# Summing the squares of x block by block, and a GroupNorm split by head, in a hybrid decoder layer on eight cores

### What does this kernel compute?

```python
h = modulate(rms_norm(x, norm_ffn1[l]), sh1, sc1)
x = x + g1[:, None, :] * (0.5 * swiglu(h, ffn1_w13[l], ffn1_w2[l]))      # D_FF = 2816

h = modulate(rms_norm(x, norm_mix[l]), sh2, sc2)
q, k, v, g, u, a_r, a_p = jnp.split(h @ w_in[l], split_pts, axis=-1)     # width 9216
ret = head_group_norm(retention_chunkwise(rope(q), rope(k) * 256**-0.5, v), ret_gn_w[l])
y_r = (silu(g) * ret) @ w_ret_branch[l]
y_p = causal_multiscale_pool(u, pool_lin[l], pool_scale[l]) @ w_pool_branch[l]
x = x + g2[:, None, :] * ((sigmoid(a_r) * y_r + sigmoid(a_p) * y_p) @ w_out[l])

h = modulate(rms_norm(x, norm_ffn2[l]), sh3, sc3)
x = x + g3[:, None, :] * (0.5 * swiglu(h, ffn2_w13[l], ffn2_w2[l]))
return rms_norm(x, norm_final)

# retention, per chunk of 128 positions and head (4 heads, DK 256, DV 512):
inner = (qi @ ki.T * inner_decay) @ vi
cross = (qi * q_decay) @ state
state = chunk_decay * state + (ki * k_decay).T @ vi
# head_group_norm: (y - mean) * rsqrt(var + EPS) over the 512 values of a head
```

### Which lines change?

The squares of x and the matmuls that sum them leave `rms_mod` and move to each place where a block of x is written: the transposition of x, the end of the first FFN, the output projection of the mixer. The second FFN does not get them. `rsd` and `tmpn` move to another part of SBUF, and a second buffer of squares, `sq2`, is used by the output projection. In the retention, mean, variance, root, reciprocal and bias of GroupNorm become small operations of each head, the normalisation of head h - 1 is placed behind the statistics of head h, and the state update moves ahead of the transposes and gating.

```diff
-    rsd = sb(N0, (512,), F32)
-    tmpn = [sb(N0 + 2048, (512,), F32), sb(N0 + 4096, (512,), F32)]
+    st6h = [sb(N0 + h * 512, (6,), F32) for h in range(4)]
+    mvh = [sb(N0 + 2048 + h * 512, (2,), F32) for h in range(4)]
+    sc3 = [sb(N0 + 4096 + h * 512, (3,), F32) for h in range(4)]
...
+    sq2 = ar(8 * KB, (8, 512), BF16)
+    rsd = ar(34 * KB, (512,), F32)
+    tmpn = [ar(36 * KB, (512,), F32), ar(38 * KB, (512,), F32)]
...
+    sqsel = [sq]
+
+    def x_updated(dc):
+        K.act(sqsel[0][dc, :], xT[dc, :], AF.Square)
+        K.mm(P[7].f(), onesb.all(), sqsel[0][dc, :], dc == 0, dc == 7)
+
     def rms_mod(n, b):
-        for dc in range(8):
-            K.act(sq[dc, :], xT[dc, :], AF.Square)
-        for dc in range(8):
-            K.mm(P[7].f(), onesb.all(), sq[dc, :], dc == 0, dc == 7)
         K.act(rsd.all(), P[7].f(), AF.Sqrt, bias=EPS)
...
             K.stt("dve", xT[ds, :], po.f(), Gsc[n, b, ds:ds + 1], xT[ds, :], ALU.mult, ALU.add)
+            if l == 0:
+                sqsel[0] = sq
+                x_updated(ds)
...
+            def gn_tail(h, pos_=pos_):
+                K.recip(sc3[h][1:2], sc3[h][0:1])
+                K.stt("dve", sc3[h][2:3], mvh[h][0:1], -1.0, sc3[h][1:2], ALU.mult, ALU.mult)
+                K.act(on_t[h, :], pos_[h].f(), AF.Identity, scale=sc3[h][1:2], bias=sc3[h][2:3])
             for h in range(4):
-                K.add("dve", (lambda e, h=h, pp=pos_[h]: e.bn_stats(out=st6[h, :].ap, in_=pp.f().ap)), [pos_[h].f()], [st6[h, :]])
-                K.add("dve", (lambda e, h=h: e.bn_aggr(out=mv[h, :].ap, in_=st6[h, :].ap)), [st6[h, :]], [mv[h, :]])
-            K.act(sq4.all(), Ref(mv.full[:, :, 1], mv.all().gr), AF.Sqrt, bias=EPS)
-            K.recip(rs4.all(), sq4.all())
-            K.stt("dve", nb4.all(), Ref(mv.full[:, :, 0], mv.all().gr), -1.0, rs4.all(), ALU.mult, ALU.mult)
-            for h in range(4):
-                K.act(on_t[h, :], pos_[h].f(), AF.Identity, scale=rs4[h:h + 1], bias=nb4[h:h + 1])
+                K.add("dve", (lambda e, h=h, pp=pos_[h]: e.bn_stats(out=st6h[h].all().ap, in_=pp.f().ap)), [pos_[h].f()], [st6h[h].all()])
+                K.add("dve", (lambda e, h=h: e.bn_aggr(out=mvh[h].all().ap, in_=st6h[h].all().ap)), [st6h[h].all()], [mvh[h].all()])
+                K.act(sc3[h][0:1], mvh[h][1:2], AF.Sqrt, bias=EPS)
+                if h >= 1:
+                    gn_tail(h - 1)
+            gn_tail(3)
+            for h in range(4):
+                for dc in range(2):
+                    pu = ps_next()
+                    K.mm(pu.f(), kd[h * 256 + dc * 128:h * 256 + (dc + 1) * 128], v_tok[c, h * 512:(h + 1) * 512], True, True)
+                    K.stt("dve", stF[h, dc, :], stF[h, dc, :], cdec[h], pu.f(), ALU.mult, ALU.add)
+                    K.copy("act", stB[h, dc, :], stF[h, dc, :])
             for h in range(4):
                 pg = ps_next()
...
-            for h in range(4):
-                for dc in range(2):
-                    pu = ps_next()
-                    K.mm(pu.f(), kd[h * 256 + dc * 128:h * 256 + (dc + 1) * 128], v_tok[c, h * 512:(h + 1) * 512], True, True)
-                    K.stt("dve", stF[h, dc, :], stF[h, dc, :], cdec[h], pu.f(), ALU.mult, ALU.add)
-                    K.copy("act", stB[h, dc, :], stF[h, dc, :])
...
                 K.stt("dve", xT[ds, :], p.f(), Gsc[1, b, ds:ds + 1], xT[ds, :], ALU.mult, ALU.add)
+                sqsel[0] = sq2
+                x_updated(ds)
...
             K.copy("act" if dc % 2 else "dve", xT[dc, :], p.f())
+            sqsel[0] = sq
+            x_updated(dc)
```

More of the change, by code:

```diff
@@ L597, in mixer @@
                     K.mm(po.f(), qd[2 * h + dc, :], stB[h, dc, :], False, dc == 1)
-            if sub < 4:
-                break
+            def gn_tail(h, pos_=pos_):
+                K.recip(sc3[h][1:2], sc3[h][0:1])
+                K.stt("dve", sc3[h][2:3], mvh[h][0:1], -1.0, sc3[h][1:2], ALU.mult, ALU.mult)
+                K.act(on_t[h, :], pos_[h].f(), AF.Identity, scale=sc3[h][1:2], bias=sc3[h][2:3])
             for h in range(4):
-                K.add("dve", (lambda e, h=h, pp=pos_[h]: e.bn_stats(out=st6[h, :].ap, in_=pp.f().ap)), [pos_[h].f()], [st6[h, :]])
-                K.add("dve", (lambda e, h=h: e.bn_aggr(out=mv[h, :].ap, in_=st6[h, :].ap)), [st6[h, :]], [mv[h, :]])
-            K.act(sq4.all(), Ref(mv.full[:, :, 1], mv.all().gr), AF.Sqrt, bias=EPS)
-            K.recip(rs4.all(), sq4.all())
-            K.stt("dve", nb4.all(), Ref(mv.full[:, :, 0], mv.all().gr), -1.0, rs4.all(), ALU.mult, ALU.mult)
-            if sub < 5:
-                break
-            for h in range(4):
-                K.act(on_t[h, :], pos_[h].f(), AF.Identity, scale=rs4[h:h + 1], bias=nb4[h:h + 1])
-            if sub < 6:
-                break
+                K.add("dve", (lambda e, h=h, pp=pos_[h]: e.bn_stats(out=st6h[h].all().ap, in_=pp.f().ap)), [pos_[h].f()], [st6h[h].all()])
[4 more added lines that the diff above has]
+            gn_tail(3)
+            for h in range(4):
+                for dc in range(2):
[3 more added lines that the diff above has]
+                    K.copy("act", stB[h, dc, :], stF[h, dc, :])
             for h in range(4):
@@ L619, in mixer @@
                           ALU.mult, ALU.mult)
-            if sub < 7:
-                break
-            for h in range(4):
-                for dc in range(2):
-                    pu = ps_next()
-                    K.mm(pu.f(), kd[h * 256 + dc * 128:h * 256 + (dc + 1) * 128], v_tok[c, h * 512:(h + 1) * 512], True, True)
-                    K.stt("dve", stF[h, dc, :], stF[h, dc, :], cdec[h], pu.f(), ALU.mult, ALU.add)
-                    K.copy("act", stB[h, dc, :], stF[h, dc, :])
         if mlim[0] < 3:
```

### Where does the old version spend its time?

The page is one execution under the profiler, slowest core; times in us unless marked ns, Lnnn a source line. Parts: engine busy times, 40 slices in busy tenths (PEclk is TensorE's granted clock), DMA queues, the critical chain, the costliest instruction groups (busy, mean ns, idle before and its releaser), DMA issues.

```text
span 5601.6 us, 55053 instructions; the slowest of 8 cores (5527.9 to 5601.6 us)
## 1 busy us (share of the span) xinstructions
PE 4259.3 (76%) x18754; PEld 2015.8 (36%) x18754; DVE 1317.1 (24%) x2314; ACT 1197.0 (21%) x1947; POOL 810.8 (14%) x628
## 2 busy tenths in 40 slices
PE   5740049778877889778977898798868897789778
PEld 5740013334333333333433433333323333334333
DVE  0000002411133222422241214212242224122412
ACT  0000011311222122322132223212222223221321
POOL 0011112020021102020202002200211020201020
PEclk9975567789888989888988998898979898889889
DMA  9999983132422334133323332233313331333132
GB/s 189 178 161 105 103 113 112 59 119 94 157 102 72 134 124 141 64 118 121 132 71 113 132 124 91 84 127 140 128 57 134 124 134 64 120 122 133 69 109 102
DMA packets 227133, 640.49 MB, mean 114 GB/s; under 512 B 56224, under 2 KB 133168, under 8 KB 177328
## 3 DMA queue, kind: packets, MB, share of 16 engines
q1 hardware_dynamic: 103568, 574.57, 29.8%
q0 software_dynamic: 123296, 62.40, 11.2%
HBM read 682.53 MB, written 79.17 MB: 136 GB/s over the span
## 4 chain that ended last, share of the span: by engine, by line
PE 65%; issue 16%; DVE 8%; POOL 7%; ACT 4%; DVEq 0%; ACTq 0%; POOLq 0%
PE ps L197 64%; POOL arena L212 5%; DVE arena L215 4%; ACT arena L208 3%; PE ps L201 2%; DVE arena L232 2%; DVE arena L212 1%; DVE arena L601 1%; POOL s L410 1%; ACT L208 0%; DVE arena L602 0%; POOL s_in L410 0%; DVEq L272 0%; ACTq L272 0%; ACT arena L228 0%
## 5 line engine op out<-in xcount | busy, mean ns | idle before, releaser
L197 PE MATMUL ps<-arena 128*128 128x512 bf16 (+1 forms) x17472 | 4087.5, 394 | 1096.1 <-ACT arena L208 705.9
L197 PEld LDWEIGHTS ps<-arena 128*128 128x128 bf16 (+1 forms) x17472 | 1882.4, 116 | 3275.5 <-issue 1668.3
L212 POOL TENSOR_TENSOR arena<-arena 128x512 bf16<-128x512 f32 (+7 forms) x512 | 707.4, 1402 | 3296.7 <-DVE arena L232 2204.4
L208 ACT ACTIVATE arena<-ps 128x512 f32<-128x512 f32 (+2 forms) x697 | 413.3, 596 | 1613.5 <-PE ps L197 1246.4
L212 DVE TENSOR_TENSOR arena<-ps,arena 128x512 f32<-128x512 f32 (+2 forms) x450 | 312.1, 723 | 1429.0 <-PE ps L197 1425.4
L212 DVE TENSOR_TENSOR arena<-arena,ps 128x512 bf16<-128x512 f32 x352 | 242.2, 688 | 1592.3 <-PE ps L197 1592.3
L208 ACT ACTIVATE arena<-arena 128x512 bf16<-128x512 f32 (+1 forms) x448 | 277.7, 644 | 1287.3 <-POOL arena L212 593.4
L215 DVE SCALAR_TENSOR_TENSOR arena<-ps,arena 128x128 bf16<-128x128 bf16 (+1 forms) x768 | 324.6, 478 | 655.5 <-PE ps L197 565.5
L201 PE MATMUL ps<-arena 128*128 128x128 bf16 (+1 forms) x1282 | 183.1, 298 | 231.5 <-ACT arena L208 127.9
L201 PEld LDWEIGHTS ps<-arena 128*128 128x128 bf16 (+1 forms) x1282 | 135.3, 140 | 295.4 <-issue 291.4
L228 ACT COPY arena<-ps 128x512 f32<-128x512 f32 x96 | 55.5, 585 | 644.0 <-PE ps L201 341.1
(11 more groups left out here) (16 smaller groups left out, 91.0 us busy)
## 6 DMA issues: line engine op xcount, KB each, us to landing
arena<-s SPq DMA_DIRECT2D x176, 1024.0 KB, 5.0
arena<-s_in SPq DMA_DIRECT2D x144, 1024.0 KB, 4.8
arena<-s SPq DMA_DIRECT2D x128, 704.0 KB, 4.2
arena<-ada_w SPq DMA_DIRECT2D x18, 2048.0 KB, 20.8
arena<-s_r SPq DMA_DIRECT2D x32, 1024.0 KB, 4.8
s<-ffn_w POOLq DMA_DIRECT2D x44, 512.0 KB, 65.6
s_in<-w_in POOLq DMA_DIRECT2D x18, 1024.0 KB, 94.0
arena<-x SPq DMA_DIRECT2D x32, 512.0 KB, 6.8
```

Of the source, the lines that this page charges most:

```text
L197: return self.add("pe", lambda e: e.matmul(out.ap, lhsT=lhsT.ap, rhs=rhs.ap, start=start, stop=stop), rd, [out])
L208: return e.activation(out=out.ap, in_=in_.ap, func=func, bias=self._a(bias), scale=self._a(scale), **kw)
L212: return self.add(eng, lambda e: e.tensor_tensor(out=out.ap, in0=a.ap, in1=b.ap, op=op), [a, b], [out])
```

### How long did it take before?

| | us |
|---|---|
| time, median of 2 runs | 5770.53 |
| the two runs | 5609.65 and 5931.4 |
| the profiled execution's own time | 5603.14 |
| its span, slowest core (fastest) | 5601.6 (5527.9) |
| TensorE busy | 4259.3 (76%) |
| VectorE busy | 1317.1 (24%) |
| ScalarE busy | 1197.0 (21%) |
| GpSimd busy | 810.8 (14%) |
| chain that ended last | TensorE 65%, issue 16%, VectorE 8%, GpSimd 7%, ScalarE 4% |

### What was expected?

TensorE, running its queue in order, was taken as the bound. (13.4 + 12 + 13 - 2) x 8 tiles = +291 us on 5603 to 5610 gave 5,900 us, range 5,790 to 6,040; chance of slower 0.93.

### Did it help?

New time over old: 1.055, so slower.

The changed kernel is slower: the ratio of its time to that of the kernel before is 1.055, with a 95% interval from 1.0507 to 1.0593. The medians of all runs are 5,913.7 us (11 runs, the lowest 5,862.8) and 5,563.5 us (10 runs, the lowest 5,554.4). The ratio leaves out runs in which the cores of one die or of both were held at a lower clock; in the others, called undisturbed here, the difference is about 305 us. The profiled execution of the changed kernel took 5,872.2 us.

What follows compares the result with a forecast made beforehand.

Steps and rivals of the forecast that it cites:

- three losses: Per tile: end of the first FFN +13.4 us, output projection +12 us, transposition of x +13 us.
- one gain: Retention: state updates fill TensorE while GroupNorm runs, -0.6 us a chunk, -2 us a tile.
- this mechanism: Where x is written: in-order TensorE must wait for VectorE's update and ScalarE's square at every block, 1.7 us a wait.
- a way to end near 5,650 us: Strongest way to end not slower: retention chunks, 20 us each, shed 8 us, and fewer waits are exposed than counted.
- First FFN: End of the first FFN: seven more waits, 11.9 us, and seven summing matmuls of 0.22 us, 1.5: +13.4 us a tile.
- Output projection: Output projection: the same seven waits as the first FFN, less 1.3 us regained: +12 us a tile.
- The 1.3 us: Output projection: regained because its squares, which started only after the last update, no longer trail it.
- Transposition of x: Transposition of x: about 10 us pipelined becomes eight chains of 2.9 us, 23 us, or +13 a tile.
- Retention: Retention: waits of 1.78 and 0.40 us removed, small operations added at about 1.6: -0.6 a chunk, -2 us a tile.
- the three added pairs of small operations: GroupNorm in the retention: three more small reciprocal and multiply pairs cost about 1.6 us a chunk.
- The clock: TensorE's half rate after pauses (0.53 against 0.22 us a matmul) may spread into the output projection; no total given.

### Why was the prediction right?

The forecast was 5,900 us, slower, with a range from 5,790 to 6,040; the kernel is 5.5% slower, at about 5,863 to 5,872 us in most undisturbed runs. It is some 30 us below the forecast, for two reasons that partly cancel: the forecast added its sum to 5,603 to 5,610 us, where the kernel before takes about 5,555 in most runs, and its sum, 291 us, was some 15 us short of the 305 measured. That the sum is this close is partly luck: its three losses were each 2 to 3 us a tile too small, and its one gain 4 us a tile too small.

**The main cause.** Each summing matmul stands in TensorE's queue right behind the matmuls that produce its block of x, so TensorE stands still while VectorE updates the block (in the transposition of x, VectorE and ScalarE copy the blocks in turn) and ScalarE squares it, 24 times a tile. With the same squares in the same places and only the summing matmuls taken back to the start of the norm, the kernel took 5,507.7 us instead of about 5,866: the loss of 305 us turned into a gain of about 45 us, of which the retention part of the change alone (GroupNorm by head, the state update moved ahead) gives 28 to 38. With each sum issued one block later it took 5,541 to 5,549 us. The prediction named this mechanism and it held. The forecast also saw a way to end near 5,650 us, if the retention gained 8 us a chunk and fewer waits were exposed than counted. It did not come about: in the traces every block of all three places pays its wait.

**First FFN: +13.4 us a tile was forecast, +15.5 measured** (48.65 against 33.17 us from the first to the last update). The forecast took 1.7 us for a wait and 0.22 for a summing matmul. The trace shows up to 1.86 us idle, and a burst of 23 matmuls that lasts 5.12 us, where 22 in unbroken flow took 4.75. One matmul more is 0.22 us; the other 0.15 is that the last matmul of a burst must be finished before VectorE can start, and one that stands alone lasts 0.38 us at the full rate, where one in flow adds 0.216: 22 x 0.216 + 0.38 is 5.13. (The whole stretch between two norms grew by 14.7 us only; the part ahead of the first update became a little shorter.)

**Output projection: +12 us was forecast, +15.2 measured** (mostly 28.5 against 12.1 us from the first to the last update, less 1.3 us that the norm behind it gained). The 1.3 us came as forecast, since the squares no longer wait for the last block. The rest of the miss is a block of about 5.5 us at the start, at half rate in most tiles, and the same 0.15 us for the end of each burst in the others.

**Transposition of x: +13 us was forecast, +15.4 measured** (25.5 against 10.1 us from the last multiplications of the store ahead of it to the norm's reciprocal). The old length was taken as 10 us, which is right. The new one was taken as 23: the chain of transposes, copy, square and sum was counted at 2.9 us a block and takes 3.05, at half rate throughout; eight of them are 24.4 us, and the remaining 1.1 lie at the two ends of the chain. The forecast took what an operation adds in a stream; in a chain it stands alone and takes longer, four transposes 1.06 us instead of 0.93 and a square 0.63 instead of 0.53.

**Retention: -2 us a tile was forecast, -6.2 measured** in the mixer of a kernel with this part alone, the squares summed in the norm as before. This is the term that was sized worst in proportion. Of the four retention chunks of one tile, VectorE's part of GroupNorm became 0.9 us longer a chunk (6.3 against 5.4 us from the first statistics on, mean of three chunks), although a wait of 0.40 us left it; so the three added pairs of small operations cost 1.3 us, not 1.6. The four chunks of that tile of the changed kernel gained 0.6 to 1.5 us each, 4.2 us together where 2.4 were counted. And the hand-over to the next stage had no term at all: the next projection's first product follows 12.4 us after VectorE's last retention operation rather than 14.5. The traces show the reason. In both kernels TensorE works without a pause from its last transposes of the tile's retention to that product, on 90 matmuls in 21.7 us before and on 82 in 17.6 us with this part alone. The eight that are gone are those of the state update; they had stood there and run at half rate, mostly 0.43 us each.

**The clock.** The forecast allowed that the half rate might spread into the output projection. It does so in the first block of eight, in six of the eight tiles of the profiled core; in the other two this block runs at the full rate and takes 3.89 us. These are four stretches of the changed kernel: the first block of the output projection, its others, the end of the first FFN, and the transposition of x (busy us of each engine, then the granted clock of TensorE, the DMA share and GB/s):

```profile
3125.00:3131.00 6.00, 3.83 (x9) 1.33 (x10) 0.75 (x1) 0.63 (x1) 0.01 (x1) 0.72 0.95 303
3131.00:3155.00 24.00, 12.76 (x54) 5.06 (x54) 5.16 (x7) 3.77 (x6) 0.00 (x0) 1.00 0.55 187
3426.00:3476.00 50.00, 36.12 (x160) 15.65 (x161) 5.61 (x8) 4.41 (x7) 0.00 (x0) 1.00 0.37 128
3306.00:3330.00 24.00, 10.28 (x35) 6.69 (x36) 2.99 (x5) 7.67 (x13) 0.00 (x0) 0.50 0.71 240
```

Behind pauses of 1.8 us between bursts of 5.1 us the granted clock stays at 1.00 (2.4 GHz), and even with bursts of 2.1 us in the output projection. Where TensorE alternates short transposes with pauses it stays at 0.50 (1.2 GHz), as it did there before the change. So the loss is waiting time and hardly clock: the half-rate block costs up to 5.58 - 3.83 = 1.75 us, about 10 us of the 305 over the six tiles. In the transposition the half rate is not new, but it now lengthens a chain that nothing hides: four transposes take 1.06 us there, and 0.60 at the full rate. The Trainium skill, "TensorE: Matmul & The Clock Gate", section "HAM oscillation — how this bites in real kernels", says that waits between groups of matmuls can send the clock down again for each group. The long wait of a norm agrees: in the kernel before, TensorE waited 8.1 us there, and a lone matmul took 0.38 us ahead of the wait and 0.58 behind it. The 1.8 us pauses of the first FFN do not show it (1.00); the example in that section has longer waits. In the transposition of x the clock had fallen before the stage began, so its 0.50 says nothing on either side.

The mean granted clock of the whole execution was between 0.852 and 0.862, by core, before and is 0.895 after, although the kernel is slower. That is no gain. In the first tile TensorE executes nothing for some 410 us, and in this stretch the granted clock stood at 0.50 before and at 1.00 after; over a later tile it is 0.88 before and 0.87 after.

### What carries over to other kernels?

An operation that collects results on an in-order engine belongs behind enough of that engine's independent work to cover the chain that feeds it: before moving it next to its producer, add up that chain (here 1.8 us for update, square and hops) and compare it with the work queued in between, which here was none. Starting the side work early (the squares) brought 1.3 us a tile in the output projection and cost about 1.0 in the transposition of x; only the consumer in the bottleneck's queue had to stay late, or one block behind. Work that fills a bottleneck's wait, such as the state update during GroupNorm, can pay twice, once for the wait and once for what the next stage no longer finds queued: here 4.2 and 2.1 us a tile.

### What did the runs show of the hardware?

A burst of matmuls costs more than its count: 23 matmuls behind a pause of 1.8 us took 5.12 us at a granted clock of 1.00, where 22 in an unbroken stream took 4.75, so the one more matmul and the pause's effect on the burst came to 0.37 us, of which the matmul is 0.22. A single matmul between pauses took 0.38 us at the full rate and 0.58 at half, where one in a stream added 0.22 and 0.43 to 0.53. A pause of 1.8 us in every 6.9 us did not lower the granted clock, nor did 1.74 us in every 3.8 us once it was up; in the transposition of x, with a pause of 1.54 to 1.67 us in every 3.05 us, it stayed at the 0.50 that it had on entering. When the sums were issued one block later, and the pauses there fell to 0.4 us, the four transposes of a block went from 1.06 to 0.60 us in the middle of the stage.
